# A streaming encoder block on eight cores: a first tile of 468 columns, meta columns left out after the mixers, 17 weight slots, interleaved down products

### What does this kernel compute?

```python
h = jnp.concatenate([meta, x], axis=1)                       # (B, 16+4096, 1024)
u = rmsnorm(h, norm_mix_g[l])
proj = u @ w_in[l]
q_pre, f_pre, i_pre, og_pre, xp, ga, gb = jnp.split(proj, SPLIT_IDX, axis=-1)
o = hgrn2_mixer(q_pre, f_pre, i_pre, lbs[l])                 # recurrence over the tokens, 8 heads
o = rmsnorm(o ...)
ya = (o * jax.nn.sigmoid(og_pre.astype(f32))).astype(h.dtype) @ w_br_hgrn[l]
yb = pool_mixer(xp, w_pool_grp[l], pool_scale[l]) @ w_br_pool[l]   # trailing means of 2, 4, 8, 16 tokens
mixed = jax.nn.sigmoid(ga) * ya + jax.nn.sigmoid(gb) * yb
h = h + mixed @ w_out[l]
u = rmsnorm(h, norm_ffn_g[l])
h = h + (jax.nn.silu(u @ w_ffn_gate[l]) * (u @ w_ffn_up[l])) @ w_ffn_down[l]   # d_ff = 2816
return rmsnorm(h, final_norm_g)[:, N_META:]
```

### What does the change do?

- `SIZES` becomes one tile of 468 columns, seven of 456 and a last one of 452. The sum is 4112 as before.
- In tile 0, `lo = 16`: merge, output projection, second norm, feed forward and last norm work on columns 16 to 468 alone, 452 columns. The other stages of tile 0 take all 468.
- `NSLOT` goes from 18 to 17. The room (2 KB a partition) goes to the buffers, which are now 468 elements long where they hold tile 0.
- In `s_ffn` the first two output blocks' down products are interleaved: (0,0), (0,1), (1,0), (1,1), (0,2), (1,2), then the rest as before. Two banks are held meanwhile.
- `QI` is now `QW` = 256 + 3 x 117 = 607 elements long (`alloc` makes it 608). The reset mask for 468 columns lies in `ACT[21]`, which tile 0 does not need until later.

So `U[0]` begins 3 x (608 + 468) + 2 x 1024 = 5276 elements, 10552 bytes, into `ba`, 8 past a multiple of 16, and each next buffer 936 bytes on, again 8 past one: all moving operands, those in `ba` as well, now begin 0 or 8 bytes past a multiple of 16 (in tile 0 after the merge too, since 16 columns are 32 bytes).

```diff
 NTILES = 9
-NTM = 460
-SIZES = [456] * 7 + [460] * 2
+NTF = 468
+NTM = 456
+SIZES = [NTF] + [456] * 7 + [452]
 OFFS = [sum(SIZES[:i]) for i in range(NTILES)]
 DFF = 2816
 NFC = DFF // 128
 EPS = 1e-6
 UW = 1024
-NSLOT = 18
+NSLOT = 17
 LAG = 8
 PG = 7
 PRE = 1
...
-    FSZ = 24912
-    BSZ = 38030
+    FSZ = 25120
+    BSZ = 38496
...
-        H = [[FA.alloc(NTM) for _ in range(8)] for _ in range(NH)]
-        HALL = [Buf(fa_t, None, h[0].off, 8 * NTM) for h in H]
+        H = [[FA.alloc(NTM if i else NTF) for _ in range(8)] for i in range(NH)]
+        HALL = [Buf(fa_t, None, h[0].off, 8 * h[0].n) for h in H]
+        QW = 256 + 3 * (NTF // 4)
...
-            blk = FA.alloc(4 * NTM)
-            HS.append(dict(blk=blk, qs=blk.sub(0, NTM), th=blk.sub(NTM, NTM), en=blk.sub(2 * NTM, NTM), eb=blk.sub(3 * NTM, NTM),
-                           QI=BA.alloc(128 + 474), Kb=BA.alloc(NTM)))
+            blk = FA.alloc(4 * NTF)
+            HS.append(dict(blk=blk, qs=blk.sub(0, NTF), th=blk.sub(NTF, NTF), en=blk.sub(2 * NTF, NTF), eb=blk.sub(3 * NTF, NTF),
+                           QI=BA.alloc(QW), Kb=BA.alloc(NTF)))
...
-        U = [BA.alloc(NTM) for _ in range(8)]
-        U2 = [BA.alloc(NTM) for _ in range(8)]
-        ACT = [BA.alloc(NTM) for _ in range(NFC)]
+        U = [BA.alloc(NTF) for _ in range(8)]
+        U2 = [BA.alloc(NTF) for _ in range(8)]
+        ACT = [BA.alloc(NTF) for _ in range(NFC)]
...
-        RM = {456: BA.alloc(456), 460: BA.alloc(460)}
+        RM = {n: (ACT[NFC - 1] if n == NTF and n not in SIZES[1:] else BA.alloc(n)) for n in sorted(set(SIZES))}
...
         def s_merge(t):
-            nt = SIZES[t]
+            nt, lo = SIZES[t], NMETA if t == 0 else 0
...
-                yield mm(b1, [(t, f"WGB{j}")], U, nt)
+                yield mm(b1, [(t, f"WGB{j}")], U, nt, c0=lo)
                 b2 = yield Bank()
-                yield mm(b2, [(t, f"WBP{j}")], YP, nt)
+                yield mm(b2, [(t, f"WBP{j}")], YP, nt, c0=lo)
...
-                    yield dve(lambda e: e.scalar_tensor_tensor(out=hb[j].ap(0, nt), in0=ps[b][:, 0:nt], scalar=0.5, in1=hb[j].ap(0, nt), op0=ALU.mult, op1=ALU.add),
-                              [PS(b), hb[j].rg(0, nt)], [hb[j].rg(0, nt)], banks=[b], flags=[("res", t, j)])
+                    yield dve(lambda e: e.scalar_tensor_tensor(out=hb[j].ap(lo, nt), in0=ps[b][:, 0:nt - lo], scalar=0.5, in1=hb[j].ap(lo, nt), op0=ALU.mult, op1=ALU.add),
+                              [PS(b), hb[j].rg(lo, nt)], [hb[j].rg(lo, nt)], banks=[b], flags=[("res", t, j)])
...
-                            apply_gate=Gate(("u2free", t - 1)) if t else None, out_flag="u2")
+                            apply_gate=Gate(("u2free", t - 1)) if t else None, out_flag="u2", c0=0 if t else NMETA)
...
-            cuts = [0, nt] if t < n_tiles - 1 else [0, nt // 2, nt]
+            cuts = [lo, nt] if t < n_tiles - 1 else [0, nt // 2, nt]
             for c0, c1 in zip(cuts, cuts[1:]):
                 yield Spawn(3, s_norm3(t, c0, c1))
-                for j in range(8):
-                    b = yield Bank()
-                    k0 = 0
-                    for i, nk in enumerate((8, 8, 6)):
-                        yield Gate(*[("act", t, k) for k in range(k0, k0 + nk)])
-                        yield mm(b, [(t, f"WD{j}{i}")], ACT[k0:k0 + nk], nt, start=(i == 0), stop=(i == 2), c0=c0, c1=c1)
-                        k0 += nk
+                dbank = {}
+                order = [(0, 0), (0, 1), (1, 0), (1, 1), (0, 2), (1, 2)] + [(j, i) for j in range(2, 8) for i in range(3)]
+                for j, i in order:
+                    if i == 0:
+                        dbank[j] = yield Bank()
+                    b, k0, nk = dbank[j], 8 * i, (8, 8, 6)[i]
+                    yield Gate(*[("act", t, k) for k in range(k0, k0 + nk)])
+                    yield mm(b, [(t, f"WD{j}{i}")], ACT[k0:k0 + nk], nt, start=(i == 0), stop=(i == 2), c0=c0, c1=c1)
+                    if i < 2:
+                        continue
 
                     def ev(b=b, j=j, c0=c0, c1=c1):
...
```

More of the change, by code:

```diff
@@ L297, in build_nc @@
         GTB = [HS[2]["en"], HS[2]["eb"]]
[L298 to L301, removed]
+        THG = [FA.alloc(NTF) for _ in range(3)]
+        XPW = 16 + NTF
+        OSB = [FA.alloc(NTF) for _ in range(2)]
+        RS = [FA.alloc(NTF) for _ in range(2)]
         XP, SA, SB = (HS[2]["blk"].sub(i * XPW, XPW) for i in range(3))
-        SG = [FA.alloc(NTM) for _ in range(2)]
-        RSTD = [FA.alloc(NTM) for _ in range(3)]
+        SG = [FA.alloc(NTF) for _ in range(2)]
+        RSTD = [FA.alloc(NTF) for _ in range(3)]
         HALO = FA.alloc(64)
@@ L855, in s_merge @@
                 yield Spawn(1, ev1())
                 b3 = yield Bank()
[L857 removed]
+                yield mm(b3, [(t, f"WGA{j}")], U, nt, c0=lo, flags=[("ufree", t)] if j == 7 else ())
                 b4 = yield Bank()
[L859 removed]
+                yield mm(b4, [(t, f"WBH{j}")], GO, nt, c0=lo)
                 def ev2(b3=b3, b4=b4, gta=gta, gtb=gtb, j=j):
[L862 to L864 removed]
+                    yield act(lambda e: e.activation(out=gta.ap(lo, nt), in_=ps[b3][:, 0:nt - lo], func=AF.Tanh, scale=0.5), [PS(b3)], [gta.rg(lo, nt)], tset="S", banks=[b3])
+                    yield dve(lambda e: e.scalar_tensor_tensor(out=gta.ap(lo, nt), in0=gta.ap(lo, nt), scalar=1.0, in1=ps[b4][:, 0:nt - lo], op0=ALU.add, op1=ALU.mult),
+                              [gta.rg(lo, nt), PS(b4)], [gta.rg(lo, nt)], banks=[b4])
@@ L865, in ev2 @@
                     yield Gate(("mixb", t, j))
-                    yield pool(t, lambda e: e.tensor_tensor(out=MIX[j].ap(0, nt), in0=gta.ap(0, nt), in1=gtb.ap(0, nt), op=ALU.add),
-                               [gta.rg(0, nt), gtb.rg(0, nt)], [MIX[j].rg(0, nt)], dur=1.0, flags=[("mix", t, j)])
+                    yield pool(t, lambda e: e.tensor_tensor(out=MIX[j].ap(lo, nt), in0=gta.ap(lo, nt), in1=gtb.ap(lo, nt), op=ALU.add),
+                               [gta.rg(lo, nt), gtb.rg(lo, nt)], [MIX[j].rg(lo, nt)], dur=1.0, flags=[("mix", t, j)])
@@ L896, in s_ffn @@
                 bg = yield Bank()
[L897 removed]
+                yield mm(bg, [(t, f"WG{fc}")], U2, nt, c0=lo)
                 bu = yield Bank()
[L899 removed]
+                yield mm(bu, [(t, f"WU{fc}")], U2, nt, c0=lo, flags=[("u2free", t)] if fc == NFC - 1 else ())
                 if fc >= 2:
@@ L930, in s_norm3 @@
                 yield Count(("fin", t - 1), 8)
-            yield from norm(t, hb, P_G3, hb, RSTD[2 if c0 == 0 else 0], "split" if last else "sum" if t >= POOL_FROM - 2 else "mm", gates=[Gate(("dn", t, j, c0)) for j in range(8)],
+            yield from norm(t, hb, P_G3, hb, RSTD[2 if c0 <= NMETA else 0], "split" if last else "sum" if t >= POOL_FROM - 2 else "mm", gates=[Gate(("dn", t, j, c0)) for j in range(8)],
                             out_flag="fin", c0=c0, c1=c1)
```

47 lines of the change are left out of this document (20 added, 27 removed).

### What does the profiler show before the change?

The page is one execution under the profiler, slowest core; times in us unless marked ns, Lnnn a source line. Parts: engine busy times, 40 slices in busy tenths (PEclk is TensorE's granted clock), DMA queues, the critical chain, the costliest instruction groups (busy, mean ns, idle before and its releaser), DMA issues.

```text
span 2168.7 us, 38075 instructions; the slowest of 8 cores (2158.5 to 2168.7 us)
## 1 busy us (share of the span) xinstructions
PE 2088.9 (96%) x11476; PEld 1106.8 (51%) x11476; DVE 1001.8 (46%) x1756; ACT 1007.0 (46%) x1492; POOL 574.0 (26%) x671
## 2 busy tenths in 40 slices
PE   6777998999999999999999999999999999999997
PEld 3432554555555555555555555555555555554447
DVE  4644453447534742474246523662357235732223
ACT  4832763258415742464247623662358324731111
POOL 3121120001105251423243143314332414223300
PEclk9988999999999999999999999999999999999999
DMA  9999999887565666557555755575557555565577
GB/s 202 211 198 249 217 223 238 228 213 221 147 183 154 186 190 177 158 156 225 170 151 170 223 162 159 168 222 162 166 164 199 180 173 158 165 175 174 169 197 191
DMA packets 232789, 405.24 MB, mean 187 GB/s; under 512 B 24208, under 2 KB 66704, under 8 KB 232592
## 3 DMA queue, kind: packets, MB, share of 16 engines
q1 hardware_dynamic: 210080, 364.62, 57.6%
q0 software_dynamic: 20880, 36.32, 11.7%
q10 hardware_dynamic: 1632, 1.88, 0.4%
HBM read 385.94 MB, written 53.08 MB: 202 GB/s over the span
## 4 chain that ended last, share of the span: by engine, by line
PE 84%; DMA 12%; SPq 1%; issue 1%; DVE 1%; ACT 1%; POOL 0%; DVEq 0%; POOLq 0%; ACTq 0%
PE psa L496 75%; DMA wsc<-wr 6%; DMA wr<-wpk 5%; PE psa L661 5%; DMA wr<-wsc 1%; PE psa L782 1%; SPq L364 1%; PE psa L796 1%; PE psa L815 1%; PE psa L816 1%; PE psa L831 0%; DMA fa<-xT 0%; PE psa L620 0%; PE psa L601 0%; DVE ba L630 0%
## 5 line engine op out<-in xcount | busy, mean ns | idle before, releaser
L496 PE MATMUL psa<-ba,wr 128*128 128x456 bf16 (+2 forms) x8960 | 1776.7, 354 | 19.8 <-DVE ba L546 6.6
L496 PEld LDWEIGHTS psa<-ba,wr 128*128 128x128 bf16 x8960 | 868.1, 98 | 830.2 <-issue 40.6
L906 DVE TENSOR_TENSOR ba<-psa,fa 128x456 bf16<-128x456 f32 (+1 forms) x198 | 124.5, 631 | 250.8 <-PE psa L496 213.0
L905 ACT ACTIVATE fa<-psa 128x456 f32<-128x456 f32 (+1 forms) x198 | 107.1, 551 | 217.1 <-PE psa L496 185.1
L589 POOL TENSOR_TENSOR fa<-fa 128x456 f32<-128x456 f32 (+1 forms) x160 | 158.0, 996 | 161.8 <-DMA fa<-xT 76.9
L773 POOL TENSOR_TENSOR ba<-fa 128x456 bf16<-128x456 f32 (+1 forms) x48 | 61.1, 1272 | 480.7 <-ACT fa L756 257.9
L363 POOL DMA_DIRECT2D wr<-wpk x145 | 76.8, 535 | 373.8 <-DMA wsc<-wr 180.6
L661 PE MATMUL psa<-wr,ba 128*114 128x512 bf16 (+1 forms) x576 | 136.6, 384 | 3.0 <-DMA wr<-wpk 3.0
L765 DVE TENSOR_TENSOR_SCAN fa<-ba,fa 128x456 f32<-128x456 bf16 (+1 forms) x72 | 83.4, 1159 | 120.1 <-ACT fa L763 120.0
L866 POOL TENSOR_TENSOR fa<-fa 128x456 bf16<-128x456 f32 (+1 forms) x48 | 55.3, 1152 | 289.2 <-DVE fa L863 289.2
L863 DVE SCALAR_TENSOR_TENSOR fa<-fa,psa 128x456 f32<-128x456 f32 (+1 forms) x72 | 45.3, 629 | 165.9 <-PE psa L496 165.9
(11 more groups left out here) (84 smaller groups left out, 1767.2 us busy)
## 6 DMA issues: line engine op xcount, KB each, us to landing
wr<-wsc SPq DMA_DIRECT2D x1040, 256.0 KB, 3.0
wr<-wpk POOLq DMA_DIRECT2D x128, 256.0 KB, 14.3
wsc<-wr SPq DMA_DIRECT2D x128, 256.0 KB, 18.3
wr<-wsc SPq DMA_DIRECT2D x72, 192.0 KB, 2.8
fa<-xT SPq DMA_DIRECT2D x6, 1824.0 KB, 13.9
outT<-fa SPq DMA_DIRECT2D x6, 1824.0 KB, 11.0
wr<-wsc SPq DMA_DIRECT2D x72, 128.0 KB, 2.3
fa<-xT SPq DMA_DIRECT2D x2, 1840.0 KB, 13.2
```

The costliest lines, as they stand in the source:

```text
L496: last = e.matmul(ps[bank][:, 0:c1 - c0], lhsT=sl[0].ap(i * 128, (i + 1) * 128), rhs=s_.ap(c0, c1), start=(start and i == 0), stop=(stop a ...
L905: yield act(lambda e: e.activation(out=sg.ap(0, nt), in_=ps[bg][:, 0:nt], func=AF.Silu), [PS(bg)], [sg.rg(0, nt)], tset="S", banks=[bg])
L906: yield dve(lambda e: e.tensor_tensor(out=ACT[fc].ap(0, nt), in0=ps[bu][:, 0:nt], in1=sg.ap(0, nt), op=ALU.mult), [PS(bu), sg.rg(0, nt)], ...
```

### What were the times without the change?

| | |
|---|---|
| runs | 2168.37 us median of 3 (2167.31 to 2170.85) |
| the profiled execution | 2170.29 us, its span 2168.7 us (slowest core) |
| spans of the 8 cores | 2158.5 to 2168.7 us |
| mean granted TensorE clock | 0.985 to 0.987 of full speed |
| busy: TensorE matmul | 2088.9 us, 96% of the span |
| busy: weight load / VectorE / ScalarE / GpSimd | 51% / 46% / 46% / 26% |
| DMA | 405.24 MB, mean 187 GB/s |

### What happened to the run time?

About level: a run takes 0.42% less time than it did.

The changed kernel takes 2159.95 us (median of 6 runs) against 2167.74 us of the kernel before (6 runs): a ratio of 0.9958, 95% interval 0.9943 to 0.9972, so 6 to 12 us faster. Two more series on other chips gave 0.9981 (0.9966 to 0.9996) and 0.9968 (0.9953 to 0.9982). The mean of the three is 0.9969, 6.7 us. The ratios compare only the executions in which no core had a lowered mean clock, the medians all of them. The forecast was 14.9 us. The profiled execution took 2161.53 us, its span 2159.5.

What follows compares the result with a forecast made beforehand. After 352 us TensorE's matmuls bound the kernel; before, tile 0's weight traffic does. Terms of 6.2 + 4.1 + 5.4 + 0.7 = 16.4 us less and 1.5 more took the median from 2168.4 to 2153.5 us, range 2149.0 to 2163.0.

Steps and rivals of the forecast that it cites:

- parts 1 to 4: Matmuls after 352 us: operand address, tile 7 at 456, tile 8 at 452, tile 0's late matmuls; 16.4 us less.
- two of the rivals (2162.0 and 2162.3): Only width counts, as measured in `ba` (2162.0 us, chance 0.18); new waits between engines (2162.3 us, chance 0.09).
- The rule against part 1: Skill page prices warm matmuls by columns alone, N/2.4 + 2.5 ns; address worth nothing, parts 1 to 4 total 5.5 us.
- part 1: Matmuls of 456 columns from `ba` after 352 us: the new operand address saves 1.1 ns each, 6.2 us.
- part 3: Tile 8's matmuls go from 460 to 452 columns, at 190.8 ns each: 5.4 us less.
- Part 5: Tile 0 from the merge on: leaving out 16 meta columns counts for nothing, under a load's cover.
- Part 6: Weights ring with 17 slots: steady part nothing, tile 0 a delay of 1.5 us, range -7 to +5.
- my mark of 356: TensorE's last DMA wait should end at 352 to 356 us.
- the 365 at which the slots would have bound: Sign for the slots rival (2171.5 us, chance 0.05): TensorE's last DMA wait ends after 365 us.
- Part 7: Interleaved down products: no TensorE wait for `ACT[21]` or a bank from 352 to 2150 us, so 0.
- before, the planner's order had none in 1800 us: Argument against new engine waits: the old order showed no such waits, with the same kinds of moves between tiles.
- the rival of new waits: Reordered products around down projections: one 1.1 us wait in each of eight tiles, 8.8 us, 2162.3 us; chance 0.09.

Runs made afterwards that it cites:

- e1: Kernel before with only each QI buffer 608 elements long instead of 602, so operands in `ba` begin 0 or 8 bytes past a multiple of 16: 2159.73 for 2169.34 us, 0.9959.
- g1: Changed kernel with the meta columns kept, tile 0 working on all 468 columns throughout: 0.9965 of the time before.
- e2: Kernel before with only 17 weight slots instead of 18: 1.0007 of the time before.
- e3: Kernel before with only the first two output blocks' down products interleaved: 1.0010 of the time before.
- f4: The changed kernel itself run again, on the third chip: 0.9968 of the time before.
- e4: Kernel before with only the widths reordered to one tile of 460, seven of 456, one of 460, shifting row starts in DRAM: 1.0011 of the time before.
- f2: Changed kernel with one tile of 464 and eight of 456 columns, still 17 slots: 0.9969 of the time before.
- g2: Changed kernel with the planner counting loads of x for tile 3 on as landing 6 us later: 0.9945 of the time before.
- f3: Changed kernel with one tile of 464 and eight of 456 columns, and 18 slots: 0.9945 of the time before.
- g3: Changed kernel with one tile of 464 and eight of 456 columns, 18 slots and the meta columns kept: 0.9948 of the time before.

### Why was the prediction right, and where it missed?

The direction, the mechanism of parts 1 to 4 and the range held; the gain was forecast at 14.9 us and is 7.8 by the medians shown, 6.7 in the mean of three series. The time alone would not have shown the mechanism: 2159.95 us lies nearer to two of the rivals (2162.0 and 2162.3) than to the forecast of 2153.5. What decides is e1 and the distances of starts. And that the range held has some luck in it: it begins at a gain of 5.4 us, and the second series of the same kernel gave 4.1.

- **Parts 1 to 4, 16.4 us: right in price and mechanism.** 192.5 and 190.9 ns stand in the profile as forecast, and e1 shows the address as the cause of the first, 8.9 us with its effect on tiles 7 and 8 (its run of 248 matmuls of 460 columns takes 48.33 us, 194.9 ns each, where the earlier trace rows have 196.5). About 2.0 of the 16.4 us lie ahead of matmul 3100; of the 14.4 behind it 12.9 came, the same in three profiles. The missing 1.5 us are five pauses of 0.2 to 0.3 us and one of 0.5 that before had not: in the timeline the x16 at 927.63 us is followed by L817 at 930.93, 3.30 us later, where another such run takes 3.08 (921.00 to 924.08).

```profile
921.00 3.24 PE L498 MATMUL psa<-ba,wr 128*128 128x456 bf16 x16
924.08 0.36 PE L833 MATMUL psa<-ba 128*128 128x456 bf16 x1
...
927.63 3.25 PE L498 MATMUL psa<-ba,wr 128*128 128x456 bf16 x16
930.93 0.21 PE L817 MATMUL psa<-ba 114*128 114x114 bf16 x1
```

- **The rule against part 1.** "TensorE: Matmul & The Clock Gate", section "Back-to-back issue gap" of the Trainium skill gives 192.5 ns for 456 columns and, by the same formula, 190.8 for 452. The changed kernel agrees with both (192.5, 190.9); the kernel before did not (193.6), and what lay between was the address. The section gives the formula for a single matmul and says that it over-counts in a stream at large N; the streams here do not bear that out (192.5 ns at 456 columns, some 216 at 512 by the starts of L661 and L663). Nor is the formula whole: it fits 456 columns at 0 and at 8 bytes past a multiple of 16, but 452 only in the mean (190.0 ns at 0, 191.7 at 8), and 460 at neither (193.4 at 0, 196.4 or more at 8, for 194.2). So the forecast's 190.8 for 452, and with it part 3, came out in part by luck: two prices lie about it on both sides.
- **Part 5, the meta columns, 0: right**, for the reason given, as far as g1 can tell. The cover is the load that ends the last wait.
- **Part 6, the slot, +1.5: the size is not contradicted (e2: +1.5, -0.4 to +3.7), the reason was wrong.** The write-back that moved was moved by the columns left out (it is back in g1), and cost nothing that shows. The last load wait ended at 361.78 us on the slowest core, between my mark of 356 and the 365 at which the slots would have bound. How much of the time ahead of matmul 1700 is the slot's can't be told: cores differ there by 10 us and more in one run.
- **Part 7, the interleaving, 0: missed by about 1 us** (0.9 us of pauses in e3).
- **The step that failed: "before, the planner's order had none in 1800 us", used against the rival of new waits.** The rival came true once, and it was dear. On the slowest core: 3.1 us of wait, 1.7 of slower clock (from 554.26 to 561.39 us are 7.1 us for two sums, four of L784 and 24 matmuls of L498, 5.4 us at full clock), 0.7 for ScalarE and 0.2 for VectorE near 500 and 521 us: 5.7 us; in the mean of the cores the stretch from 2500 to 3100 lost 2.6 to 4.7. And the premise did not hold for the kernel before either: the earlier trace rows are the waits of its slowest core, core 5, where this sum waited 0.1 us, but on cores 0 and 3 it waited 1.5 us. Core 3, TensorE's timeline:

```profile
550.81 0.35 PE L601 MATMUL psa<-ba 128*128 128x456 bf16 x1
552.70 0.35 PE L601 MATMUL psa<-ba 128*128 128x456 bf16 x1 [1.53 <-POOL ba L593]
```

  So it was on the edge before, and e1 shows 2.6 us of it on one core with nothing but faster matmuls. In the changed kernel it waits 2.4 us in the mean of the cores, for 0.4 before. Two more things push that way. In TensorE's new order that sum stands 16 matmuls earlier, 3.1 us. And the new widths make the stores of the middle tiles 6 us slower, of which my text has nothing: I read where operands begin on the chip, and not where the rows of tiles begin in DRAM. Tile 0's store, the load of x for tile 3 behind it on SP and in the same buffer, GpSimd's sums and TensorE form one chain:

```profile
535.89 2.16 POOL L591 TENSOR_TENSOR fa<-fa 128x456 f32<-128x456 f32 x2 [76.38 <-DMA fa<-xT]
...
552.97 1.14 POOL L595 TENSOR_TENSOR ba<-fa 128x456 bf16<-128x456 f32 x1 [0.33 <-POOL fa L591]
```

How much of the store's time reaches the sum is seen from tile 0's store itself, first before and then with the change (the DMA issue of 500 to 525 us, then SP's timeline):

```profile
outT<-fa SPq DMA_DIRECT2D x1, 1760.0 KB, 10.0
...
507.75 0.39 SPq L574 DMA_DIRECT2D outT<-fa  x1
521.02 0.38 SPq L566 DMA_DIRECT2D fa<-xT  x1
```
```profile
outT<-fa SPq DMA_DIRECT2D x1, 1808.0 KB, 14.2
...
508.38 0.39 SPq L576 DMA_DIRECT2D outT<-fa  x1
522.65 0.38 SPq L568 DMA_DIRECT2D fa<-xT  x1
```

Eight weight loads stand between the two on SP, and the load of x is issued 13.2 to 13.3 us behind the store on all cores of the kernel before and on seven of the changed one; only a store that takes longer than that delays x, here by 1.0 us (in f4 by up to 4.0, in e4 by 4.1 and 4.5 on cores 0 and 1). In the mean of the cores GpSimd begins 26.5 us behind the store's issue, for 25.7 before. So by these numbers the earlier place of the sum (3.1 us) weighs more in the changed kernel than its transfers (0.8 us), and f2, with a fast store and the sum 24 matmuls earlier than before, still waits. The two were not measured apart in the changed kernel itself. GpSimd had been idle 76 us, so its share of busy time (26%) says nothing; once x is there it needs 18 us before TensorE can go on.

The account in the mean of the cores, from the table's first row: 14.4 us were expected behind matmul 3100 and 12.9 came; between 1700 and 3100 a gain was expected and 3.0 us were lost, the wait with its clock; ahead of 1700 1.3 us were lost, where the forecast had 1.5 for the slot less a small gain. Together that is 8.6 us faster, and 9.1 by the ratio.

### What carries over to other kernels?

An edit of tile widths moves three things besides the widths: where operands begin on the chip, where rows begin in DRAM, and the places that a planner gives to other work; each needs its own row before a sum is made. Look at the waits of all cores and not of the slowest alone: a wait that only some cores have marks a chain with no slack, and a faster engine runs into it first. A wait costs more than its length when TensorE's clock falls behind it, and the cheapest cure may be an order, as the one number in g2 shows, or widths that keep the rows at multiples of 32 bytes together with an order that leaves the sum its time, as in f3 and g3.
